# First projection of the mix block on the raw stream, and prompt transposes copied by key half

## What was changed

In each layer the weights of job J_R are multiplied in place by the norm's gain, and this job's matmuls take xT in place of hT. The last tile's sum of squares, the inverse roots and their spreading stand among the job's thirds in TensorE's order. ScalarE copies the spread inverse roots from PSUM to the tile `mix_inv`, VectorE makes the 8 tiles of hT from that copy, and the copies of J_R's result out of PSUM become multiplications by `mix_inv`. For the first layer the gains are fetched into `cols` and the weights scaled after the seventh tile of x is copied. In prompt attention, the order of the transposed pieces is by key half, and then by head; the values of the block before stand between the halves; the tile of the low key half is doubled.

```diff
-        ptt = region((wdf, 2 * T), 2, NTT, P)
+        ptt_low = [region((wdf, 2 * T), 2, NTT // 2, P), region((big, 12800 + T), 2, NTT // 2, P)]
+        ptt_high = region((wdf, 3 * T), 2, NTT // 2, P)
+
+        def ptt(i, hh, k0, k1):
+
+            return ptt_low[i % 2][:, hh, k0:k1, :] if k1 <= 4 else ptt_high[:, hh, k0 - 4:k1 - 4, :]
+
         vp = [fv[:, 0:NTT, 0:P], fv[:, 0:NTT, P:2 * P], region((wdf, 4 * T), NTT, P), region((ringf, 0), NTT, P)]
         rbc = region((big, 12800), T)
-        rrow = region((big, 12800 + T), T)[0:2]
+        rrow = region((big, mixB0 - NT), T)[0:2]
...
-        pieces = lambda i: [(hh, c) for hh in range(2) for c in range(1 + i // 4)]
+        pieces = lambda i: [(hh, c) for c in range(1 + i // 4) for hh in range(2)]
...
-                      *[y for u in PAIRS_Q for y in [f"{u}ko"] + [x for i in QB for x in of_pair(u, ([f"S{ahead(i)}"] if ahead(i) else []) + ([f"V{i - 1}"] if i else []) + piece_names(i, None))]
+                      *[y for u in PAIRS_Q for y in [f"{u}ko"] + [x for i in QB for x in of_pair(u, ([f"S{ahead(i)}"] if ahead(i) else []) + piece_names(i, None)[:2] + ([f"V{i - 1}"] if i else []) + piece_names(i, None)[2:])]
...
+                if t == 0:
+                    pe.wait_ge(one_done, 4)
+                    pe.sem_inc(passed, 1)
+                    for b in range(4):
+                        mm(ps[32 * b:32 * b + 32, 6, 0:TP], ones[:, 0:32], hT[:, 0, 0:TP], True, False)
...
-            NRM_PE.seen = KT
             with pe.Fori(0, DEPTH) as l:
-                norm_rows(2 * l)
+                NRM_PE.start()
+                NRM_PE.seen = KT - 1
+                pe.wait_ge(mix_gain_in, l + 1)
+                pe.wait_ge(evac[0], l * HALF + 1)
+                pe.sem_inc(passed, 1)
+
+                def first_rows(b, ks):
+
+                    for k in ks:
+                        if b == 0 and k == KT - 1:
+                            pe.wait_ge(evac[1], l * HALF + 1)
+                        last = mm(ps[:, b, 0:TB], ring[:, 0, k, :], xT[:, k, TB * b:TB * b + TB], k == 0, k == KT - 1)
+                    return last
+
+                first_rows(0, range(KT))
+                norm_sum(2 * l, KT - 1)
+                first_rows(1, range(4))
+                pe.wait_ge(n_act, NRM_ACT.at(2 * l, "rstd"))
+                for b in range(4):
+                    last = mm(ps[:, 3 + b, 0:TP], share[32 * b:32 * b + 32, :], nrs[32 * b:32 * b + 32, :])
+                NRM_PE.mark(last, n_pe, "rows")
+                first_rows(1, range(4, KT))
+                first_rows(2, range(KT)).then_inc(gemm_done, 1)
+                pe.wait_ge(mix_inv_rms, l + 1)
                 PR_PE.start()
...
-                for j in range(J_R, J_FQ):
-                    job_fm(l, j, h_tile, norm=2 * l if j == J_R else None, between=beside.get(j))
+                for j in range(J_R + 1, J_FQ):
+                    job_fm(l, j, h_tile, norm=2 * l if j == J_R + 1 else None, between=beside.get(j))
...
-                            last = mm(ps[r, 6 + i // 4, P * (i % 4):P * (i % 4) + P], vp[u][:, k, r], ptt[:, hh, k, :], k == 0, k == i)
+                            last = mm(ps[r, 6 + i // 4, P * (i % 4):P * (i % 4) + P], vp[u][:, k, r], ptt(i, hh, k, k + 1).rearrange("p a b -> p (a b)"), k == 0, k == i)
...
                             scores(u, ahead(i))
+                        probs(u, i, 0)
                         if i:
                             values(u, i - 1)
                         if u == 3 and i == NTT - 1:
                             past_gates_turned()
-                        probs(u, i)
+                        probs(u, i, 1)
...
-                norm_sum(2 * l + 2, KT - 1)
...
-                on((n_pe, NRM_PE.at(it, "rows")))
+                on((mix_inv_rms, l + 1))
+                v.sem_inc(passed, 1)
                 for k in range(KT):
-                    NRM_DVE.mark(v.scalar_tensor_tensor(hT[:, k, :].rearrange("p (a b) -> p a b", a=4), xT[:, k, :].rearrange("p (a b) -> p a b", a=4),
-                                                        col(gain, k), ps[:, 4:8, 0:TP], ALU.mult, ALU.mult), n_dve, f"h{k}")
+                    NRM_DVE.mark(v.scalar_tensor_tensor(hT[:, k, :], xT[:, k, :], col(gain, k), mix_inv, ALU.mult, ALU.mult), n_dve, f"h{k}")
+
+            def vectors(i):
+
+                v.tensor_copy(cols[:, :].unsqueeze(1), cols_all[:, i, :]).then_inc(cols_ready, 1)
+
+            def first_weights_scaled():
+
+                v.tensor_tensor(ring[:, 0, :, :], ring[:, 0, :, :], cols[:, COLS["ln_mix"][0]:COLS["ln_mix"][0] + KT].unsqueeze(2).to_broadcast((P, KT, P)),
+                                ALU.mult).then_inc(mix_gain_in, 1)
 
             v.memset(ones[:, :], 1.0).then_inc(one_done, 1)
...
+                if t == NTT - 2:
+                    v.wait_ge(cols_in[0], 16 * NCOLS_IN)
+                    v.sem_inc(passed, 1)
+                    vectors(slice(0, 1))
+                    v.wait_ge(cols_ready, 1)
+                    v.wait_ge(loaded[0], 16)
+                    first_weights_scaled()
...
-                v.tensor_copy(r[:, 1:1 + 2 * TB].rearrange("p (a b) -> p a b", a=2), ps[:, s:s + 2, 0:TB])
-                v.tensor_copy(r[:, 1 + 2 * TB:1 + T], ps[:, s + 2, 0:T - 2 * TB])
                 rb = r[:, 1 + T:PW].rearrange("p (b t) -> p b t", t=TS + 1)
-                v.tensor_copy(rb[:, :, 1:], ps[:, s + 2, T - 2 * TB:TB].rearrange("p (b t) -> p b t", t=TS))
+                parts = ((r[:, 1:1 + 2 * TB].rearrange("p (a b) -> p a b", a=2), ps[:, s:s + 2, 0:TB], mix_inv[:, 0:2 * TB].rearrange("p (a b) -> p a b", a=2)),
+                         (r[:, 1 + 2 * TB:1 + T], ps[:, s + 2, 0:T - 2 * TB], mix_inv[:, 2 * TB:T]),
+                         (rb[:, :, 1:], ps[:, s + 2, T - 2 * TB:TB].rearrange("p (b t) -> p b t", t=TS), mix_inv[:, T:NT].rearrange("p (b t) -> p b t", t=TS)),
+                         (shout[:, ROW[j], :], ps[:, s + 2, T - 2 * TB - 1:TB:TS], mix_inv[:, T - 1:NT:TS]))
                 v.tensor_copy(rb[:, :, 0], shin[:, ROW[j], :])
-                v.tensor_copy(shout[:, ROW[j], :], ps[:, s + 2, T - 2 * TB - 1:TB:TS]).then_inc(evac[j % 2], 1)
-
-            v.sem_inc(n_dve, KT)
-            NRM_DVE.seen = KT
+                for dst, src, inverse in parts:
+                    last = v.tensor_tensor(dst, src, inverse, ALU.mult) if j == J_R else v.tensor_copy(dst, src)
+                last.then_inc(evac[j % 2], 1)
+
+            v.sem_inc(n_dve, KT - 1)
+            v.wait_ge(n_pe, KT - 1)
+            v.tensor_tensor(nsq[:, (KT - 1) % 2, :], xT[:, KT - 1, :], xT[:, KT - 1, :], ALU.mult).then_inc(n_dve, 1)
             with v.Fori(0, DEPTH) as l:
-
-                v.wait_ge(cols_in[0], 16 * NCOLS_IN)
-                v.wait_ge(cols_in[1], l * (16 * NCOLS_IN) + 1)
-                v.tensor_copy(cols[:, :].unsqueeze(1), cols_all[:, bass.ds(l, 1), :]).then_inc(cols_ready, 1)
-                v.wait_ge(cols_ready, l + 1)
+                NRM_DVE.start()
+                NRM_DVE.seen = KT
...
+                    if j == KT - 1:
+                        v.wait_ge(cols_in[1], 16 * NCOLS_IN)
+                        v.sem_inc(passed, 1)
+                        vectors(bass.ds(DEPTH - 1 - l, 1))
+                        v.wait_ge(cols_ready, l + 2)
+                        v.wait_ge(loaded[0], l * (16 * JOBS // RING) + (16 * JOBS // RING + 16))
+                        v.sem_inc(passed, 1)
+                        first_weights_scaled()
...
                 NRM_ACT.start()
+                log_exp()
                 on((n_pe, NRM_PE.at(it, "sum7")))
                 NRM_ACT.mark(act(nrs, ps[:, 6, 0:TP], ACT.Ln, scale=1.0 / D, bias=EPS), n_act, "ln")
                 on((n_act, NRM_ACT.at(it, "ln")))
                 NRM_ACT.mark(act(nrs, nrs, ACT.Exp, scale=-0.5), n_act, "rstd")
+                if which == 0:
+                    on((n_pe, NRM_PE.at(it, "rows")))
+                    a.sem_inc(passed, 1)
+                    a.copy(mix_inv.rearrange("p (a b) -> p a b", a=4), ps[:, 3:7, 0:TP]).then_inc(mix_inv_rms, 1)
 
```

More of the change, by code:

```diff
@@ L342, in right @@
                     "P5": hT[:, 0:4, hi], "P6": tcomb[:, 1, :, lo], "P7": tcomb[:, 0, :, lo]}
+        mix_inv = region((big, 4 * XW), NT)
         nsq = region((sil, 0), 2, NT)
@@ L509, in build @@
         x_out, x_back = sem("x_out"), sem("x_back")
+        mix_gain_in, mix_inv_rms = sem("first_weights_scaled"), sem("mix_inverse_rms_copied")
         FF_DVE = Steps(*[f"{u}{c}{x}" for u in "gu" for c in range(2)
@@ L978, in x_sums @@
                     b = a // TP
-                    for k in range(KT):
-                        last = mm(ps[32 * b:32 * b + 32, 6, a - TP * b:e - TP * b], ones[:, 0:32], xsq[t % 2][:, k, a - P * t:e - P * t], k == 0, k == KT - 1)
+                    for k in range(KT - 1):
+                        last = mm(ps[32 * b:32 * b + 32, 6, a - TP * b:e - TP * b], ones[:, 0:32], xsq[t % 2][:, k, a - P * t:e - P * t], False, False)
```

(12 more changed lines are left out.)

## The computation

```python
def layer(x, pos, lp, fox_past, rwkv_S, rwkv_shift, ret_R):
    m, fox_rows, rwkv_S, rwkv_shift, ret_R = mixer(rms_norm(x, lp['ln_mix_g']), pos, lp, fox_past, rwkv_S, rwkv_shift, ret_R)
    x = x + m
    h = rms_norm(x, lp['ln_ffn_g'])
    x = x + (jax.nn.silu(h @ lp['w_gate']) * (h @ lp['w_up'])) @ lp['w_down']
    return x, fox_rows, rwkv_S, rwkv_shift, ret_R

def mixer(h, pos, lp, fox_past, rwkv_S, rwkv_shift, ret_R):
    ...
    proj = jnp.einsum('btd,dp->btp', h, lp['w_in'])
    fq, fk, fv, f_lin, rwkv_p, eq, ek, ev, eg = _split(
        proj, [FOX_W, FOX_W, FOX_W, FOX_H, RWKV_PROJ, RET_W, RET_W, RET_W, RET_W])
    ...
    if fox_past is None:
        fo = fox_prompt(fq, fk, fv, logf)
    else:
        fo = fox_sample(fq, fk, fv, logf, *fox_past)
```

## Where the time went without the edit

| what | value |
|---|---|
| median of the runs | 4136.1 us |
| the profiled execution | 4146.77 us, its span 4145.2 us |
| TensorE (PE) busy | 3919.9 us, 95% of the span |
| VectorE (DVE) busy | 1355.4 us, 33% |
| ScalarE (ACT) busy | 637.0 us, 15% |
| mean granted TensorE clock | 0.976 of full speed |
| chain of waits | PE 86%, DVE 6%, issue 3%, ACT 1% |
| mix norm of the second layer, 2064 to 2090 us | PE busy 17.8 of 26 us, granted clock 0.80 |
| prompt attention, first layer, 804 to 940 us | PE busy 116.5, DVE 64.8, ACT 67.1 of 136 us |

### One profiled run, no edit

How to read it: one execution, slowest core, us unless ns; L and a number is a source line. 1 busy time by engine, 2 the same in 40 slices (tenths; PEclk the granted TensorE clock), 3 DMA queues, 4 the chain that set the end, 5 groups by cost and what they waited for, 6 DMA issues and landing times.

```text
span 4145.2 us, 57240 instructions
## 1 busy us (share of the span) xinstructions
PE 3919.9 (95%) x21558; PEld 2920.3 (70%) x21558; DVE 1355.4 (33%) x2893; ACT 637.0 (15%) x1281; POOL 248.1 (6%) x418
## 2 busy tenths in 40 slices
PE   8889999989989999999998999999889899999998
PEld 5577677755568888866656776876556688887665
DVE  3355323444143333200043552244431433331001
ACT  2223101343000000000021220024420000000000
POOL 2000000102000000000011000011020000000000
PEclk9999999999989999999998999999999899999998
DMA  5500111326411111211124002122182111112121
GB/s 133 26 2 1 30 54 32 96 78 219 139 42 41 40 48 43 71 47 42 36 78 16 1 7 57 31 64 80 63 296 72 31 50 40 40 40 93 29 62 42
DMA packets 292335, 250.59 MB, mean 60 GB/s; under 512 B 38973, under 2 KB 252033, under 8 KB 290833
## 3 DMA queue, kind: packets, MB, share of 16 engines
q1 hardware_dynamic: 262832, 145.42, 14.7%
q0 software_dynamic: 29280, 102.17, 7.2%
HBM read 214.70 MB, written 32.83 MB: 60 GB/s over the span
## 4 chain that ended last, share of the span: by engine, by line
PE 86%; DVE 6%; issue 3%; ACT 1%; DMA 1%; SPq 1%; another core or an unknown queue 0%; DVEq 0%; POOL 0%; ACTq 0%; POOLq 0%
PE ps L890 82%; PE ps L894 4%; DMA ring<-in_w_out 1%; SPq L581 1%; SPq L580 1%; DVE hT L2412 1%; ACT wd L2778 0%; DVE hT L1752 0%; DVE xT L1949 0%; DVE big L1994 0%; DVE big L1992 0%; DVE big L1996 0%; DVE big L1987 0%; DVE wd L1989 0%
## 5 line engine op out<-in xcount | busy, mean ns | idle before, releaser
L890 PE MATMUL ps<-hT,ring 128*128 128x352 f32 (+2 forms) x3840 | 1081.4, 443 | 18.9 <-DMA ring<-in_w_out 8.2
L890 PEld LDWEIGHTS ps<-hT,ring 128*128 128x128 f32 (+1 forms) x3840 | 708.1, 189 | 325.2 <-issue 20.7
L890 PE MATMUL ps<-big,wd 128*128 128x352 f32 (+3 forms) x2576 | 701.9, 432 | 16.1 <-DVE big L1994 7.1
L890 PEld LDWEIGHTS ps<-big,wd 128*128 128x128 f32 (+2 forms) x2576 | 456.9, 190 | 257.6 <-issue 16.1
L890 PE MATMUL ps<-xT,ring 128*128 128x264 f32 (+1 forms) x1536 | 349.6, 372 | 11.4 <-DVE xT L2440 11.4
L890 PEld LDWEIGHTS ps<-xT,ring 128*128 128x128 f32 (+1 forms) x1536 | 272.0, 185 | 61.3 <-DVE xT L2440 12.2
L890 PE MATMUL ps<-hT,wd 128*128 128x264 f32 x1056 | 258.3, 388 | 0.0
L890 PEld LDWEIGHTS ps<-ring,hT 128*128 128x128 f32 (+1 forms) x2304 | 239.6, 183 | 13.9 <-issue 12.7
L890 PE MATMUL ps<-ring,hT 128*128 128x128 f32 (+1 forms) x2304 | 242.0, 275 | 2.6 <-ACT xT L2657 2.6
L890 PEld LDWEIGHTS ps<-hT,wd 128*128 128x128 f32 x1056 | 202.2, 192 | 35.1
L2481 DVE TENSOR_TENSOR xT<-ps,xT 128x1056 f32<-128x1056 f32 x16 | 20.1, 1258 | 598.6 <-PE ps L890 598.6
(11 more groups left out here) (388 smaller groups left out, 3605.1 us busy)
## 6 DMA issues: line engine op xcount, KB each, us to landing
ring<-in_w_in SPq DMA_DIRECT2D x60, 512.0 KB, 3.8
ring<-in_w_gate SPq DMA_DIRECT2D x44, 512.0 KB, 4.3
ring<-in_w_up SPq DMA_DIRECT2D x44, 512.0 KB, 4.1
wd<-in_w_down SPq DMA_DIRECT2D x16, 1408.0 KB, 7.1
x_kept<-xT POOLq DMA_DIRECT2D x32, 528.0 KB, 3.8
xT<-x_kept POOLq DMA_DIRECT2D x32, 528.0 KB, 9.7
big<-in_cache_fox_k SPq DMA_DIRECT2D x48, 256.0 KB, 4.4
big<-in_cache_fox_k POOLq DMA_DIRECT2D x48, 256.0 KB, 5.1
```

The costliest lines, as they stand in the source:

```text
L890: return pe.matmul(out, lhsT, rhs, start=start, stop=stop, skip_group_check=True)
```

## Forecast, written ahead of the run

The prediction took TensorE to bound the kernel, the gain being its removed idle time: 11.5 + 4 + 22 = 37.5 us off 4136.1 gives 4098.6, rounded to 4099 us, with a range of 4084 to 4115.

## On the chip

The edit hardly moved the run time (-0.47%).

The changed kernel takes 4118.7 us (median of six runs, 4111.4 to 4126.6) against 4137.5 us before on the same chip: 18.8 us less, ratio 0.9953, 95% interval 0.9940 to 0.9966. It is faster, by half of the 37.5 us that were forecast. Its profiled execution has a span of 4118.4 us.

A forecast was written before the change was run, and what follows sets the result against it.

The forecast's parts named there:

- the prompt part's: Prompt attention: of 40 us TensorE waits for copies of transposed pieces, half to two thirds go, counted as 22 us.
- The mix norm's 15.5: Mix norm in both layers: TensorE idle time removed, 11.5 us in the second layer and 4 in the first.
- The forecast's own doubt: Prompt attention: transposes wait for exponentials, 64 blocks losing 0.6 us each, about 4159 us; slower by over 0.2%: chance 0.03.
- The mix norm, second layer: Next-to-last sum of squares to projection: 27.9 us becomes 16.4 without waits, so 11.5 us less.
- The mix norm, first layer: Same steps at the start, but VectorE waits some 4 us for the last parameter vector; 4 us less remain.

## Review

### Why the prediction was wrong

The forecast was 37.5 us less. The measured difference was 18.8 us (4118.7 us, ratio 0.9953). The direction held, the size did not. The term that failed is the prompt part's: 22 us forecast, 5.4 measured with that part alone. The mix norm's 15.5 came to 12.5 with that part alone.

How far the time missed hangs in part on the chip. A second comparison of the same two kernels on another chip gave 29.3 us less (0.9926, 0.9906 to 0.9946). But the waits that should have gone were there in both traces, 35.9 and 35.0 us, so the step failed whatever the chip.

**The main cause: the prompt part did not remove the waits for copied pieces, it moved them.** The forecast counted 40 us of such waits and expected half to two thirds of them, 22 us, to go, because the values now stand between the two halves of a block's pieces, so that "each bank has a copy's time to come free". The waits are still 35.9 us. A bank comes free when ScalarE has copied the piece, and ScalarE starts that copy only when the instruction ahead of it in its program is done. That is an exponential of a later block, which itself waits for VectorE's minimum. The changed kernel's timeline at one block shows it:

```profile
889.05 1.04 PE L902 MATMUL ps<-ident,wd 128*128 128x128 f32 x8
889.40 0.96 DVE L2324 CUSTOM_DVE_ANT_0 hT<-ps,hT 128x768 f32<-128x768 f32 x1 [1.42 <-PE ps L898]
890.02 1.09 PE L898 MATMUL ps<-big,wd 128*64 128x128 f32 x16
...
890.40 0.94 ACT L2837 ACTIVATE hT<-hT,big 128x768 f32<-128x768 f32 x1 [1.52 <-DVE big L2324]
...
891.34 0.56 ACT L2845 COPY wd<-ps 128x512 f32<-128x512 f32 x1
...
891.95 0.50 PE L902 MATMUL ps<-ident,wd 128*128 128x128 f32 x2 [0.84 <-ACT wd L2845]
```

The transposes of the low half start at 889.05, and ScalarE sits idle until 890.40, because next in its order is the exponential of the block ahead, whose minimum runs from 889.40. The copy starts at 891.34. TensorE has meanwhile done the values, 1.09 us, and waits 0.84 us for the bank. With this copy put ahead of the exponential in every block of the changed kernel, the same place in the timeline reads:

```profile
894.39 1.04 PE L902 MATMUL ps<-ident,wd 128*128 128x128 f32 x8
...
895.03 0.59 ACT L2845 COPY wd<-ps 128x512 f32<-128x512 f32 x1 [1.29 <-PE ps L902]
895.36 1.09 PE L898 MATMUL ps<-big,wd 128*64 128x128 f32 x16
...
896.39 0.33 PE L902 MATMUL ps<-ident,wd 128*128 128x128 f32 x1
896.50 0.69 DVE L2333 COPY wd<-ps 128x512 f32<-128x512 f32 x1
...
897.24 0.33 PE L902 MATMUL ps<-ident,wd 128*128 128x128 f32 x1 [0.53 <-DVE wd L2333]
```

The copy starts 0.64 us after the transposes, instead of 2.29, and the next transposes of that bank follow the values at once. What is left is the same fault on VectorE: its copy of the second head starts at 896.50, behind the two minima of the block ahead, and TensorE waits 0.53 us for it. Over the kernel, this move cut the piece waits from 35.9 to 21.4 us and prompt attention by 10.3 us at full clock beyond the changed kernel's 7.8. The whole was then 0.9909 of before, 40.0 us less on a chip on which the changed kernel itself was not timed. The same move in the kernel before, where the values stand ahead of all pieces, gave 0.9993, within noise: the waits of transposes fell from 24.3 to 12.9 us, but the value matmuls waited 14.6 us for ScalarE's copies where it had been 10.1, and 5.6 us for exponentials where it had been none. So neither order alone gives the gain: it takes TensorE's new order, with the piece order and the doubled tile that came with it, together with the copy in time. Which of these three is needed stays open. The Trainium skill, "PSUM — Partial Sum Buffer", section "Engine vs sequencer instructions", says that the queues of ScalarE and VectorE are strictly first in, first out. The trace agrees: ScalarE idled until 890.40 and then took the exponential first, though by an estimate from the second timeline (a copy 0.64 us after its transposes start) it could have begun the copy at about 889.69.

**What little of it the prompt part gave.** With the prompt part alone the kernel took 0.9987 of before (0.9978 to 0.9996), 5.4 us less, and in the changed kernel prompt attention lost 7.8 us at full clock, but only 3.1 us of TensorE's idle time. The forecast's own doubt, that the transposes would wait for exponentials, did not come about as named: in the changed kernel's prompt attention, in either layer, no wait of TensorE's matmuls is put down to an exponential. The exponentials came in by the copies queued behind them.

**The mix norm, second layer, forecast 11.5 us: right.** Three thirds of the projection, the last sum and the spreading follow each other in 16.4 us, as forecast, where 27.9 stood. In the windows from 2060 to 2100 us the granted clock is 0.87 before and 1.00 after. Before, TensorE waited for squares and roots, and from 2074 to 2078 us the granted clock was 0.50, which is 1.2 GHz instead of 2.4:

```profile
2071.20 0.66 PE L890 MATMUL ps<-sil,ones 128*32 128x264 f32 x8 [2.14 <-DVE sil L1745]
...
2075.35 1.26 PE L890 MATMUL ps<-hT,share 32*128 32x264 f32 x8 [3.49 <-issue]
```

The spreading took 1.26 us there and 0.73 after. The halved stretch is gone together with the waits. That agrees with the Trainium skill, "TensorE: Matmul & The Clock Gate", section "Part 1: The HAM clock gate", by which the array stands at its low clock by default and activity releases it.

**The mix norm, first layer, forecast 4 us: 2.9.** The step was right: VectorE waited 5.07 us for the last parameter vector and copied the eighth tile of x 3.2 us later than before. The size was 1.1 us off in this pair of traces, and 1.7 by the means of all traces of the two norms (2.3 us). With both layers' norm alone the kernel took 0.9971 of before (0.9960 to 0.9981), 12.5 us less, against the 15.5 forecast.

**What the forecast did not hold at all: the clock of stages that the change does not touch.** Sample attention with the output projection took 466.1 us in the trace before (clock 0.93) and 476.1 after (0.91 and 0.92). Neither part of the change can be shown to do that: the six other traces give 470.7 to 476.3 us, among them 475.9 with the norm's part alone, 475.4 with the prompt part alone and 472.9 with neither, only ScalarE's copy moved. The trace before is the exception. The other way round, from the end of the second layer's first projection to the first minimum of its prompt attention the trace before has 743.2 us at clock 0.98, and the one after 737.9 at 0.99; length times clock shows no gain there. The trace of before is itself 9.3 us above its median (4146.8 against 4137.5) and the one after 1.5 (4120.2 against 4118.7), so the two traces differ by 26.6 us and the medians by 18.8. What decides how often the clock falls in these stages stays open.

### What to carry to other kernels

When waits on a buffer are to be removed by putting work between its uses, read on the engine that frees the buffer which instruction stands ahead of the freeing one and what that instruction waits for; in the place shown the copy took 0.56 us and started 2.29 us after its transposes. An order in one engine's program and the order in the next one's may have to be changed together: moving ScalarE's copy alone gave 0.9993 here, TensorE's new order alone 0.9987, and both with the mix norm's part (0.9971 by itself) 0.9909. A total of waits is an upper bound whose terms are moved as easily as removed, so forecast it by where each wait will end next.

### What the runs showed that was not expected

- The same kernel against the same reference came to 0.9953 (0.9940 to 0.9966) on one chip and 0.9926 (0.9906 to 0.9946) on another, and the kernel before to medians of 4137.5, 4144.1 and 4154.6 us on three. Prompt attention at full clock repeated far better in traces from different chips: 316.7 and 316.7 us for the changed kernel, 317.0 for its prompt part alone, 324.5 and 323.3 with the old prompt part.
- With the same matmuls, sample attention with the output projection ran between 466.1 and 476.3 us from trace to trace, and its clock between 0.90 and 0.93: which is more than the prompt part's whole gain at full clock.
